# The feed-forward product turned by VectorE in 32x32 blocks and sixteen moves, in place of TensorE

## The diff under test

For the feed-forward product PE turns nothing any more. The step `("swap", "ff", i)` stands ahead of the first half of the chunk that follows up chunk i. In it DVE turns `AC` in blocks of 32x32 into a new tile `TF` of 4 KB per partition (two instructions, one for each 128 tokens; the blocks are laid out by the quarter q of the 128 partitions to which they belong). SP then issues sixteen DMAs, for four partition groups b of the source by four q of the destination, each of 32 partitions with 2 x 128 elements, from `TF` back to `AC`, which now holds the turned product. The step `("ffT", i)` moves from behind the first half to behind the sixth (j = 0 to j = 5); there ACT waits for the moves and makes `Fhi` from `AC` with four operations of 128x256 (`moved_hi`), and DVE makes `Flo` likewise (`moved_lo`). DVE waits for the previous chunk's moves ahead of the next swap. SP's loop is rewritten so that it walks over `line` too; the pieces keep their condition, but each load of x now stands behind the wait of piece 8 or 9 where it stood ahead of it. The new code carries branches for other stages (`x5` and such), which are not used.

```diff
--- before.py
+++ after.py
@@ -111,6 +111,9 @@
         if op1 is None:
             return self.e.tensor_scalar(o, a, s1, None, op0)
         return self.e.tensor_scalar(o, a, s1, s2, op0, op1)
+
+    def turn_blocks(self, o, i):
+        return self.e.transpose(o, i)
 
     def stt(self, o, a, s, b, op0, op1):
         return self.e.scalar_tensor_tensor(out=o, in0=a, scalar=s, in1=b, op0=op0, op1=op1)
@@ -258,6 +261,20 @@
     ND = at("ND", AR + 80, [2, 512])
     DQT, DZ = at("DQT", 16, [16, T]), at("DZ", 32, [2, D])
     Ohi, Olo = at("Ohi", AR + 32, [16, T], F32R), at("Olo", 16, [16, T], F32R)
+
+
+    SWAP = {"ff": (at("TF", AR + 80, [1024]), flat(AC))}
+    SWAPS = [("ff", i) for i in range(11)]
+
+    def turned_blocks(stage, t):
+        return SWAP[stage][0][:, :].rearrange("p (q t k c) -> p q t k c", q=4, t=2, k=4)[:, :, t]
+
+    def moved(stage, k):
+        return SWAP[stage][1][:, :].rearrange("p (b k c) -> p k b c", b=8, k=4)[:, k % 4]
+
+    def by_block(ap):
+        return ap.rearrange("p (b c) -> p b c", b=8)
+
     MROW, MASK = TMP[0:1, 768:1024], at("MASK", 121, [256], F32R)[0:1, :]
 
     banks = [nc.alloc_psum_tensor(f"ps{i}", [P, 512], F32) for i in range(8)]
@@ -503,7 +520,9 @@
         n = ("xo", i + 1) if i < 3 else ("gate", 0)
         put_each(n, 0, [("x3T", 4 * i), ("x3T", 4 * i + 2)])
     for i in range(11):
-        put(("down", 0, 0) if i == 5 else ("down", 6, 0) if i == 10 else ("gate", i + 1), 0, ("ffT", i))
+        n = ("down", 0, 0) if i == 5 else ("down", 6, 0) if i == 10 else ("gate", i + 1)
+        put(n, -1, ("swap", "ff", i))
+        put(n, 5, ("ffT", i))
     for i in range(4):
         n = ("down", 6, i + 1) if i < 3 else ("cb", 0)
         put_each(n, 0, [("x4T", 4 * i), ("x4T", 4 * i + 2)])
@@ -894,10 +913,6 @@
             elif what in ("x3T", "x4T", "x5T"):
                 e.wait_ge(*of("x_add", what[:2], k // 4, 1))
                 turn_nat(what[:2], k, X)
-            elif what == "ffT":
-                e.wait_ge(*evicted(("up", k)))
-                for q in (0, 2):
-                    turn(("ff", 4 * k + q), ("T_lo", "ff", 4 * k + q), lambda t, j: AC[:, t, (q + j) * P:(q + j + 1) * P])
             elif what == "yT":
                 e.wait_ge(*evicted(("ca", k)))
                 turn_pair("yT", 4 * k, "yT", TB)
@@ -1048,6 +1063,15 @@
                 i = e.activation(hi[:, n + 1, :], b[:, T:2 * T], scale=GAIN[stage](k + 1))
             else:
                 i = e.activation(hi[:, n:n + 2, :], kc(b[:, :]))
+            i.then_inc(*done("T_hi", stage, k))
+
+        def moved_hi(stage, k):
+            home = "x5" if stage == "x5b" else stage
+            hi, n = SPLIT[stage][0], split_slot(stage, k)
+            for b in range(4):
+                e.wait_ge(*of(f"d_move{b}", home, k // 4, 3))
+            for j in range(2):
+                i = e.activation(by_block(hi[:, n + j, :]), moved(home, k + j), scale=GAIN[stage](k + j) if stage in GAIN else 1.0)
             i.then_inc(*done("T_hi", stage, k))
 
         def evict_copy(name, dst, func=AF.Copy, scale=None):
@@ -1292,7 +1316,7 @@
             elif what == "ffT":
                 e.wait_ge(*full(("xo", 3) if k < 6 else ("down", 0, 3)))
                 for q in (0, 2):
-                    t_hi("ff", 4 * k + q, pa, "pa", ("ff", 4 * k + q))
+                    moved_hi("ff", 4 * k + q)
             elif what == "x4T":
                 e.wait_ge(*full(("up", 10)))
                 e.wait_ge(*of("fa", 0))
@@ -1406,6 +1430,32 @@
                 i = e.tensor_tensor(lo[:, n:n + 2, :], kc(b[:, :]), f(hi[:, n:n + 2, :]), AL.subtract)
             i.then_inc(*done("T_lo", stage, k))
 
+        def moved_lo(stage, k):
+            home = "x5" if stage == "x5b" else stage
+            (hi, lo), n = SPLIT[stage], split_slot(stage, k)
+            e.wait_ge(*of("T_hi", stage, k))
+            for j in range(2):
+                o, m, h = by_block(lo[:, n + j, :]), moved(home, k + j), by_block(f(hi[:, n + j, :]))
+                if stage in GAIN:
+                    i = e.stt(o, m, GAIN[stage](k + j), h, AL.mult, AL.subtract)
+                else:
+                    i = e.tensor_tensor(o, m, h, AL.subtract)
+            i.then_inc(*done("T_lo", stage, k))
+
+        def swap(stage, i):
+            n = SWAPS.index((stage, i))
+            if n:
+                for b in range(4):
+                    e.wait_ge(*of(f"d_move{b}", *SWAPS[n - 1], 3))
+            home_free = {("ff", 0): of("pa", ("qxT", 14))}
+            if i == 0 and (stage, i) in home_free:
+                e.wait_ge(*home_free[stage, i])
+            e.wait_ge(*(evicted(("up", i)) if stage == "ff" else of("x_add", stage, i, 1)))
+            for t in range(2):
+                a = AC[:, t, :] if stage == "ff" else X[:, t, i * 512:(i + 1) * 512]
+                m = e.turn_blocks(turned_blocks(stage, t), a.rearrange("p (k q c) -> p q k c", k=4, q=4))
+            m.then_inc(*done("swapped", stage, i))
+
         def add_x(name, stage, i):
             ps, c = psum(name), slice(i * 512, (i + 1) * 512)
             e.wait_ge(*full(name))
@@ -1742,6 +1792,8 @@
             k = a[0] if a else None
             if what == "x1T":
                 t_lo("x1", k, pa, ("x1", k))
+            elif what == "swap":
+                swap(*a)
             elif what == "sarg":
                 sine(k)
             elif what == "lambda":
@@ -1837,7 +1889,7 @@
                 t_lo("x3", k, pa, ("x3", k))
             elif what == "ffT":
                 for q in (4 * k, 4 * k + 2):
-                    t_lo("ff", q, pa, ("ff", q))
+                    moved_lo("ff", q)
             elif what == "x4T":
                 e.wait_ge(*of("fa", 0))
                 t_lo("x4", k, pa, ("x4", k))
@@ -2083,6 +2135,17 @@
             src, per, w = pieces[n]
             e.dma_start(kc(RAW[:, n % 4, 0:per * w], w), src).then_inc(*landed(f"d_w{n % 4}", n))
 
+        def move(stage, i):
+            turned, home = SWAP[stage]
+            e.wait_ge(*of("swapped", stage, i))
+            if i and stage != "ff":
+                e.wait_ge(*of("T_lo", "x5b" if stage == "x5" else stage, 4 * i - 2))
+            for b in range(4):
+                for q in range(4):
+                    to = home[32 * q:32 * q + 32, :].rearrange("p (t b n) -> p b t n", t=2, b=4)[:, b]
+                    e.dma_start(to, turned[32 * b:32 * b + 32, q * T:(q + 1) * T].rearrange("p (t n) -> p t n", t=2)) \
+                        .then_inc(*landed(f"d_move{b}", stage, i, q))
+
         def load_xT(q):
             e.dma_start(XT[:, 4 * q:4 * q + 4, :], C["xT"][:, 4 * q:4 * q + 4, :]).then_inc(*landed(f"d_x1T{q}", 0))
 
@@ -2094,15 +2157,24 @@
         for q in range(1, 4):
             load_xT(q)
             load_piece(q)
-        h = 0
-        for n in range(4, len(pieces)):
-            if n in (8, 9):
-                t = n - 8
-                e.dma_start(X[:, t, :], I["x"][0, t * P:(t + 1) * P, :]).then_inc(*landed(f"d_x{t}", 0))
-            while halves[h][0] < n - 3:
-                e.wait_ge(*of(*lo_event(h)))
-                h += 1
-            load_piece(n)
+        begun = 0
+        for h, (name, part, _) in enumerate(line):
+            if part == 0:
+                for what, *a in behind.get((name, -1), ()):
+                    if what == "swap":
+                        move(*a)
+            while begun <= ahead(h):
+                n = halves[begun][0] + 4
+                if piece_end(n - 4) == begun and n < len(pieces):
+                    e.wait_ge(*of(*lo_event(begun)))
+                    if n in (8, 9):
+                        t = n - 8
+                        e.dma_start(X[:, t, :], I["x"][0, t * P:(t + 1) * P, :]).then_inc(*landed(f"d_x{t}", 0))
+                    load_piece(n)
+                begun += 1
+            for what, *a in behind.get((name, part), ()):
+                if what == "swap":
+                    move(*a)
         for i in range(4):
             s = slice(i * 512, (i + 1) * 512)
             for t in range(2):
```

## What the kernel has to compute

```python
def swiglu(h, w_gate_up, w_down):
    gate, up = jnp.split(h @ w_gate_up, 2, axis=-1)
    return (jax.nn.silu(gate) * up) @ w_down
...
        x = x + swiglu(rms_norm(x, norm_g[l, 2]), w_gate_up[l], w_down[l])
```

## Where the time went without the edit

| | |
|---|---|
| median of three runs | 2383.76 us (2382.84 to 2384.13) |
| the profiled execution's own time | 2382.62 us |
| its span, first to last instruction | 2380.8 us |
| PE busy | 2366.8 us, 99% |
| DVE busy | 1379.4 us, 58% |
| ACT busy | 1112.9 us, 47% |
| POOL busy | 320.8 us, 13% |
| granted clock of PE | 1.00 |
| moved by DMA | 440.65 MB, mean 185 GB/s |

### Its profile

How to read it: one execution, slowest core, us unless ns; L and a number is a source line. 1 busy time by engine, 2 the same in 40 slices (tenths; PEclk the granted TensorE clock), 3 DMA queues, 4 the chain that set the end, 5 groups by cost and what they waited for, 6 DMA issues and landing times.

```text
span 2380.8 us, 26679 instructions
## 1 busy us (share of the span) xinstructions
PE 2366.8 (99%) x10794; PEld 1935.1 (81%) x10794; DVE 1379.4 (58%) x1835; ACT 1112.9 (47%) x1426; POOL 320.8 (13%) x256
## 2 busy tenths in 40 slices
PE   9999999999999999999999999999999999999999
PEld 6777778888888888888888888888888888877887
DVE  5676756544445554454454555669984565456554
ACT  6433646444334444443344444544556544444653
POOL 1111010000000000000000000049987000011100
PEclk9999999999999999999999999999999999999999
DMA  9575446565435655555555555555655555654454
GB/s 336 190 234 156 157 158 229 178 193 194 154 129 177 212 184 187 194 190 192 192 187 193 195 183 188 188 184 177 195 178 182 188 177 182 193 173 141 152 169 140
DMA packets 218188, 440.65 MB, mean 185 GB/s; under 512 B 9711, under 2 KB 9898, under 8 KB 217361
## 3 DMA queue, kind: packets, MB, share of 16 engines
q1 hardware_dynamic: 213328, 421.88, 53.7%
q0 software_dynamic: 4736, 17.06, 2.2%
HBM read 432.64 MB, written 2.10 MB: 183 GB/s over the span
## 4 chain that ended last, share of the span: by engine, by line
PE 95%; DVE 2%; ACT 1%; DMA 1%; issue 0%; SPq 0%; POOL 0%; DVEq 0%; ACTq 0%; POOLq 0%
PE ps L96 93%; PE ps L99 3%; DMA RAW<-in_w_in 1%; DVE WLO L108 1%; ACT WHI L102 1%; SPq L134 0%; DVE ST L119 0%; DVE Alo L116 0%; POOL ST L108 0%; DVE ED L108 0%; DVE ND L116 0%; ACT WIN L102 0%; ACT BB L102 0%; ACT Ahi L102 0%; ACT L102 0%
## 5 line engine op out<-in xcount | busy, mean ns | idle before, releaser
L108 DVE TENSOR_TENSOR WLO<-RAW,WHI 128x1024 fp32r<-128x1024 f32 x701 | 854.8, 1223 | 757.5 <-ACT WHI L102 753.1
L102 ACT ACTIVATE WHI<-RAW 128x1024 fp32r<-128x1024 f32 x793 | 837.8, 1059 | 898.8 <-PE ps L96 892.5
L96 PE MATMUL ps<-WHI,Ahi 128*128 128x512 f32 x1904 | 754.1, 396 | 2.4 <-DVE Alo L116 2.0
L96 PE MATMUL ps<-WHI,Alo 128*128 128x512 f32 x1904 | 741.3, 390 | 0.0
L96 PE MATMUL ps<-WLO,Ahi 128*128 128x512 f32 x1904 | 740.8, 389 | 0.0
L96 PEld LDWEIGHTS ps<-WHI,Ahi 128*128 128x128 f32 x1904 | 357.6, 188 | 83.2 <-issue 6.3
L96 PEld LDWEIGHTS ps<-WHI,Alo 128*128 128x128 f32 x1904 | 357.4, 188 | 75.2
L96 PEld LDWEIGHTS ps<-WLO,Ahi 128*128 128x128 f32 x1904 | 357.7, 188 | 74.7 <-issue 2.9
L113 POOL TENSOR_SCALAR ST<-ST 128x1 f32<-128x1 f32 (+3 forms) x53 | 21.3, 401 | 1710.9 <-DVE ST L119 1441.1
L108 POOL TENSOR_TENSOR WLO<-RAW,WHI 128x1024 fp32r<-128x1024 f32 x92 | 218.9, 2405 | 54.6 <-ACT WHI L102 54.2
L116 DVE SCALAR_TENSOR_TENSOR ps<-YT,GC,ps 128x256 f32<-128x256 f32 x480 | 188.8, 485 | 8.0 <-ACT ps L102 8.0
(11 more groups left out here) (307 smaller groups left out, 2058.9 us busy)
## 6 DMA issues: line engine op xcount, KB each, us to landing
RAW<-in_w_gate_up SPq DMA_DIRECT2D x88, 1024.0 KB, 5.0
RAW<-in_a_w_in SPq DMA_DIRECT2D x48, 1024.0 KB, 5.1
RAW<-in_w_down SPq DMA_DIRECT2D x44, 1024.0 KB, 5.0
RAW<-in_w_in SPq DMA_DIRECT2D x39, 1024.0 KB, 6.4
RAW<-in_w_xkv SPq DMA_DIRECT2D x32, 1024.0 KB, 5.4
RAW<-in_w_kv SPq DMA_DIRECT2D x32, 1024.0 KB, 5.4
RAW<-in_b_w_in SPq DMA_DIRECT2D x32, 1024.0 KB, 5.3
RAW<-in_w_out SPq DMA_DIRECT2D x16, 1024.0 KB, 5.0
```

The source lines that it names most:

```text
L96: return self.e.matmul(o, l, r, start=start, stop=stop, skip_group_check=True)
L102: return self.e.activation(o, i, func, scale=scale, **kw)
L108: return self.e.tensor_tensor(o, a, b, op)
```

## Expected

PE was taken to bound the kernel, busy for 99% of the span. Removed turns give 9.8 us and all additions cost 0, so 2383.8 - 9.8 = 2374.0 us; own range 2372.5 to 2375.5, stated range 2372.0 to 2378.5.

## On the chip

About level: a run takes 0.43% less time than it did.

The changed kernel takes 2373.21 us (median of five runs, 2372.81 to 2374.68) against 2383.76 for the kernel before on the same chip (2382.84 to 2385.55): a ratio of 0.9957, 95% interval 0.9942 to 0.9971. That is 10.5 us less; forecast were 9.8 less and 2374.0. The profiled execution took 2373.09 us with a span of 2371.2, against 2382.62 and 2380.8: 9.5 and 9.6 less.

What follows compares the result with a forecast made beforehand.

Steps and rivals of the forecast that it cites:

- The bound: PE busy for 99% of the 2380.8 us span and 95% of the chain; time taken out comes back at once.
- The price of a turn: Eleven blocks of eight turns leave PE: 9.6 to 10.0 us saved, the middle 9.8 taken.
- rival 4: On PE, the turns were worth their own length, 23.9 us: time 2360 us; chance 0.02.
- VectorE and ScalarE: Per chunk, transposes add 1.37 us on DVE; product parts take 2.0 us on ACT and 1.7 on DVE; cost 0.
- The issue cost d: SP's time to issue each of sixteen moves: 0.37 us taken, 0.55 the other end; last issue done at 845.7.
- Landing: Moves land 1.8 to 8.5 us after the last issue, 3 allowed; blocks there at 849, at worst 857.1.
- Deadlines: Behind an up chunk, PE notices blocks later than 857.1 us or the held weight load past 861.8; cost 0.
- Rival 1: SP's sixteen issues delay the weight load, stalling PE from 1.06 us each; at 1.2 us, time 2399; chance 0.04.
- Rivals 2 and 3: Moves do not overlap: 2501 us, chance 0.03; gain half eaten by slips, late x or slower matmuls: 2379, chance 0.07.
- The side effect: At the start, x's first load is issued at 30.4 instead of 26.49 us, landing 43.0; cost 0, bounds 0 and 3.

Runs made afterwards that it cites:

- kernel with 24 issues: The changed kernel with eight of the sixteen moves cut in two, 24 issues per chunk for the same bytes: 2374.25 us.
- kernel with 32 issues: The changed kernel with all sixteen moves cut in two, 32 issues per chunk for the same bytes: 2445.91 us, ratio 1.0260.

## Review

### Why the prediction was right, and where a step missed

- **The bound.** PE alone set the end, and what was taken from it came back in full. Shown from both sides: without the additions the same time, with the turns back 10.1 us more.
- **The price of a turn.** The middle of its two ends was taken, 9.8 us or 0.89 a block; 0.91 was measured (10.05 us for eleven blocks). The reason given for the difference, readers of PSUM, was wrong. The own length of the turns (rival 4) was no price. Nor were the 390 ns of the Trainium skill, "VectorE: DVE Perf Modes", section "The three transpose paths", which the prediction quoted and set aside: eight turns in a row take 0.109 us each here.
- **VectorE and ScalarE.** 1.30 us for the pair of transposes against 1.37; four operations 1.34 and 1.43 us against 2.0 and 1.7. Hidden as said.
- **The issue cost d, the step that missed.** The prediction took SP's own 0.37 as nearest and 0.55 as the other end; it is 0.645 with gaps, outside both. It had two rows to choose from, one from the right queue and one of the right kind of transfer, and took the queue. The kind mattered for SP too. The next load goes 4.6 us later than forecast and ACT waits for it by 1.6 us where none was forecast. The blocks are there at 852.4 instead of 849, and ACT waits 0.7 us for them, though its wait before `Fhi` was not to be ended by a DMA. It did not show in the time because both deadlines were still met.
- **Landing.** 1.9 us for a move; the two ends were 1.8 and 8.5, and 3 was allowed. The held load landed 6.1 us after its issue instead of 5.0, behind moves and weights in one queue.
- **Deadlines.** Blocks after 857.1 and loads after 861.8 were to reach PE. The first limit was tried from both sides. In the kernel with 24 issues ACT goes on at 858.66 - 838.30 + 836.89 = 857.25 by the clock of the prediction, and PE sees nothing; with 32 it goes on at 861.95 - 836.60 + 836.89 = 862.2 and PE stands 4.8 us, which puts the limit at 857.5. (838.30 and 836.60 are the starts of the eviction of up chunk 0 in these two kernels, 836.89 in the kernel before.) So it holds within 0.5 us. The limit of the load was not tried: in the kernel with 24 issues the load is in time, and with 32 PE is late already.
- **Rival 1, a wrong step in it.** It lets a dear issue decide by the load, from 1.06 us. By the prediction's own limits the blocks fail first: 839.8 + 16d + 1.9 reaches 857.1 at d = 0.96, and at 0.89 with the 3 us that it allowed for landing (both are estimates, from its numbers and the landing measured). The kernel with 32 issues shows that order. The measured 0.645 is below both, so the forecast did not depend on it. The rival's price was also too low by the clock.
- **Rivals 2 and 3.** Moves overlap: issued 0.645 us apart, each lands after 1.9 us, and all are there at 852.4, not at 868.6. Nothing of the gain was eaten: matmuls stay 0.227 us apart.
- **The side effect.** As forecast, with the landing at 42.5 and 43.0.

### What to carry to other kernels

When one engine is busy for 99%, price a removed instruction by how far it moves the next one in the chain, and spend the reading on deadlines: for each thing the busy engine needs, the time at which it becomes late. Where one delay moves several things, reckon each and take the one that is late first. For the cost of an operation that the trace lacks, a row of the same kind of transfer (0.55) was nearer here than a row of the same queue (0.37), and the truth (0.60, 0.645 with gaps) was beyond both; where rows disagree take the dearer, and see whether the cover still holds. Sixteen small moves on a queue that also feeds the weights use up slack that an average load of 58% does not show; twice as many here turned 10 us of gain into 63 us of loss (2445.91 against 2382.85).

### What the runs showed of the hardware that was not expected

- SP pays 0.59 to 0.60 us to issue a transfer of 32 KB within SBUF, whatever its pieces or partitions (32 x 2 x 128, 32 x 256, 128 x 64), and 0.43 with the source in HBM. GpSimd pays 0.54 for the same move, which then lands in 4.3 us instead of 1.9.
- Behind each of eleven stalls of 3.7 to 4.9 us PE ran at half the granted clock for a while, which cost 1.7 to 3.0 us more, 2.2 in the mean.
- A block of turns costs some 0.04 us beyond the turns themselves, whether it has eight or four of them.
- The runs of most kernels here fall into two groups some 1.4 us apart (2372.8 to 2373.2 and 2374.5 to 2374.7 for the changed one). The profiles show the clock of one early stretch beside it. From 60 to 65 us (columns as above), in the changed kernel at 2373.09 us and in the same kernel at 2374.34:

```profile
60.00:65.00 5.00, 5.00 (x22) 4.12 (x23) 1.44 (x3) 3.71 (x6) 0.00 (x0) 1.00 0.35 136
```
```profile
60.00:65.00 5.00, 5.00 (x15) 3.93 (x16) 1.43 (x3) 2.11 (x4) 0.00 (x0) 0.66 0.35 137
```

  A mean of 0.66 over 5 us is 1.7 us at full rate. Just ahead PE does the same in both: it waits 1.0 us for DVE and then runs four matmuls of 64x512 in 1.9 us. In one execution the granted clock then falls to 0.50 until about 63.3 us, in the other it stays at 1.00. Of the fourteen profiled executions five have a mean clock of 0.97 from 50 to 100 us, and nine have 1.00; the five times lie in the slower group wherever a kernel has more than one. In two of the five the low clock lies from 80 to 90 us instead. So the clock was lost here behind a wait of no more than 1.0 us, and whether it is lost changes between executions of one kernel. A difference of 1 us between two medians is therefore not taken for one between kernels here.
